# A hybrid attention and feed-forward layer on eight cores: key blocks loaded between own blocks, halo rounded ahead of the second query half, more warm-up with fill, output roundings and row reads in other places

## The chip, the cores and the metric

One Trainium2 chip, all 8 cores. Each core runs the same program on its own two query tiles of 128 rows out of 2048. The time is device microseconds of the slowest core. A profile shows for one execution what each engine did: TensorE (PE, and PEld for its weight loads), VectorE (DVE), ScalarE (ACT), GpSimd (POOL) and SyncE, whose queue issues the transfers (SP).

## The reference

One layer on x of 2048 x 1024 float32:

```python
h = rms_norm(x, norm_mix_pre)
qa, ka, va, qd, kd, vd = split(h @ w_in)          # 512, 128, 128, 512, 512, 512 columns
out_a = sliding-window attention, 8 query heads on 2 key heads, window 128, a sink per head
out_b = differential attention: 4 heads, each softmax 0 - lam * softmax 1 over all earlier chunks,
        times v (128 wide), then rms_norm per head * subln
x = x + rms_norm(concat(out_a, out_b) @ w_out, norm_mix_post)
h = rms_norm(x, norm_ffn_pre)
x = x + rms_norm((silu(h @ w_gate) * (h @ w_up)) @ w_down, norm_ffn_post)     # d_ff 2816
```

Queries and keys are rotated (rope) before the scores.

## The kernel before

**Precision.** Every weight product is three TensorE passes (`product`, L1401 to L1403): each operand is held as a rounded part "hi" and a remainder "lo", and hi*hi, hi*lo and lo*hi are added. So each block of weights or tokens that arrives needs a rounding (`hi_...`, as a rule on ScalarE) and then a remainder (`lo_...`, as a rule on VectorE) before TensorE can use it.

**Order.** The program is written out by hand: every engine runs its own list in order, and semaphores join the lists. An instruction that waits holds up everything behind it on its engine. All weight and token loads are issued by SyncE (SP), in one list with waits of its own.

**Own stage.** TensorE first runs transposes of the identity (`warm_up`, L1409) and then projects the core's two query tiles with the 24 "own blocks": 8 of differential queries, 8 of window queries (512 columns each), 8 of window keys and values (256 columns, `own_kva`). The own blocks pass through a ring of 12 buffers: SP issues block u + 12 (`load_own`, L478) when TensorE has used block u. The two token tiles of the queries come in halves (`load_own_x`). Behind all own blocks SP issues the 16 key/value blocks (`load_kvw`, L481: units 0 to 7 key weights, 8 to 15 value weights), which stay in memory, and then the halo tile, the 128 earlier tokens that the window attention needs. Units 0 to 11 are rounded by ScalarE (`hi_kvw`, L696), 12 to 15 by POOL (L591), and VectorE makes all 16 remainders (`lo_kvw`, L1014). Between them ScalarE copies the two halves of the rotated queries (`hi_q`), and rounds the halo (`hi_x(HALO)`, L673); POOL makes the halo's remainder (`lo_halo`, L597).

**Key stage.** For each of the 16 token tiles (`project(i, v)`), TensorE computes keys (v = 0) and values (v = 1), 24 passes each. VectorE and POOL rotate the keys (`rope_parts`, `rope_sum`), TensorE transposes them (`turn`, L1446), ScalarE keeps the rounded part (`hi_k`, L724) and VectorE the remainder (`lo_k`, L1076); ScalarE copies the values (`copy_v`, L738). The halo's own product stands behind the values of tile 0. The window attention (`swa`) is interleaved. The last two tiles overlap with the first scores.

**Attention.** 8 items: 4 heads times 2 query tiles (slot 0 with 8 key tiles, slot 1 with 16). TensorE makes scores two items ahead (`score`, L1533); VectorE takes the row maximum (`top_of`, L1130 and L1132) and ScalarE the exponential (`exp_unit`, L777). VectorE combines the two maps in two or three pieces (`combine`, L1161); TensorE turns the result (`turn_a`, L1542, one bank), ScalarE copies it (`copy_a`, L785), TensorE multiplies with the values (`attend`, L1558). VectorE reads the finished row (`o_read_of`, L1168), ScalarE squares it (`o_square`), POOL normalizes it (`o_scale`, L612), TensorE turns it (`o_turn`, L1567), ScalarE rounds (`o_hi`, L796) and VectorE takes the remainder (`o_lo`, L1174). In the same stretch the first blocks of the output weights are rounded (`hi_tail`, L803 and L805) with remainders by POOL (`lo_early`, blocks 0 to 3) or VectorE (`lo_tail`), and the first output products (`out_project`) run between the attention products of items 6 and 7.

**Tail.** Output projection, norm, feed-forward and the last norm, with weights through a ring of 16; the change leaves it as it is.

Of the kernel before, what the change touches and what calls it, by code (L numbers as in the profile page):

```python
# [33 lines left out]
TILES = S // P  # L34
# [32 lines left out]
KV_BY_POOL = 12  # L67
# [12 lines left out]
WARM_UP = 20  # L80
# [50 lines left out]
def out_units_beside(k, n):  # L131

    if k < ITEMS - 2:
        return []
    if k == ITEMS - 2:
        return [EARLY, EARLY + 1] if n == 1 else []
    first = EARLY + 2 + 2 * n
    return [first, first + 1]
# [26 lines left out]
def build_program():  # L165
# [132 lines left out]
    kvw_hi_late = sem("kvw_hi_late")  # L298
# [159 lines left out]
    with nc.Block() as block_:  # L458
        @block_.sync
        def _(sp):  # L460
# [60 lines left out]
            for n in range(KV_UNITS):  # L521
                load_kvw(n)
# [48 lines left out]
        def _(pool):  # L571
# [17 lines left out]
            def hi_kvw(n):  # L589
                pool.wait_ge(kvw_loaded[n], 16)  # L590
                pool.tensor_scalar(wkv_hi[:, n // KC, n % KC, :], wkv_raw[:, n // KC, n % KC, :],  # L591
                                   g_mix_col[:, n % KC:n % KC + 1], 1.0, ALU.mult, ALU.mult).then_inc(kvw_hi_late, 1)

# [48 lines left out]
            for n in range(KV_BY_POOL, KV_UNITS):  # L642
                hi_kvw(n)
# [25 lines left out]
        def _(act):  # L669
# [189 lines left out]
            for n in range(KC):  # L859
                hi_kvw(n)  # L860
            hi_q(0)
            for n in range(KC, KV_BY_POOL):
                hi_kvw(n)
            hi_q(1)
            hi_x(HALO)
# [32 lines left out]
            first, second = units_of(0), units_of(1)  # L898
            exp_unit(0, *first[0])
            hi_k(TILES - 1)  # L900
            exp_unit(0, *first[1])
            copy_v(TILES - 2)
# [5 lines left out]
            for k in range(ITEMS):  # L908
                later = units_of(k + 2) if k + 2 < ITEMS else []
                for n, (group, _) in enumerate(groups_of(k)):  # L910
                    if k == ITEMS - 2 and n == 0:
                        exp_unit(k + 1, *units_of(k + 1)[3])
                    copy_a(group)
                    for u in out_units_beside(k, n):
                        hi_tail(u)

                    if slot_of(k) == 0 and n == 0 and k < ITEMS - 2:
                        exp_unit(k + 1, *units_of(k + 1)[3])
                    elif slot_of(k) == 0 and later:
                        exp_unit(k + 2, *later[0])  # L920
                    elif slot_of(k) == 1 and n == 0 and k + 1 < ITEMS:
                        exp_unit(k + 1, *units_of(k + 1)[1])
                    elif slot_of(k) == 1 and later:
                        exp_unit(k + 2, *later[n - 1])
                    if n == 0 and k == 0:
                        mix_hi_of(1)
                    if n == 0 and k >= 1:
                        o_square(k - 1)
                    if n == 3 and k in (1, 3):
                        for u in range(k - 1, k + 1):  # L930
                            hi_tail(u)
                if k >= 1:
                    o_hi(k - 1)
            for u in range(OUT_UNITS - 2, OUT_UNITS):
                hi_tail(u)
# [50 lines left out]
        def _(dve):  # L986
# [21 lines left out]
            def lo_kvw(n):  # L1008
                v, c = divmod(n, KC)
                if n < KV_BY_POOL:  # L1010
                    dve.wait_ge(kvw_hi_done, n + 1)
                else:
                    dve.wait_ge(kvw_hi_late, n - KV_BY_POOL + 1)
# [259 lines left out]
            for i in range(TILES):  # L1273
# [6 lines left out]
                if i == TILES - 1:  # L1280
                    top_of(0, *first[0])
                elif i == TILES - 2:
                    lo_x(i + 1)
# [20 lines left out]
            rope_sum_last()  # L1304
            top_of(0, *first[1])
            lo_k(TILES - 1)
# [3 lines left out]
            top_of(1, *second[1], last=False)  # L1310
            top_of(1, *second[0], last=True)
# [4 lines left out]
            for k in range(ITEMS):  # L1316
                if k >= 1:
                    o_read_of(k - 1)
                later = units_of(k + 2) if k + 2 < ITEMS else []
                if slot_of(k) == 0:  # L1320
                    if k == ITEMS - 2:
                        for u in out_units_beside(k, 0):
                            lo_tail(u)
# [8 lines left out]
                    if k + 1 < ITEMS:  # L1332
                        combine(k + 1, 2)
# [11 lines left out]
                for n in range(1 if k == ITEMS - 2 else 0, len(groups_of(k))):  # L1345
                    for u in out_units_beside(k, n):
                        lo_tail(u)
                if k >= 1:
                    o_lo(k - 1)
            o_read_of(ITEMS - 1)  # L1350
            for u in range(OUT_UNITS - 2, OUT_UNITS):
                lo_tail(u)
# [45 lines left out]
        def _(pe):  # L1398
# [6 lines left out]
            def warm_up():  # L1405


                for _ in range(WARM_UP):
# [241 lines left out]
            for u in range(2 * KC):  # L1650
                own(u)
            own_kva(0)
# [42 lines left out]
            pe.wait_ge(rope_parted, job_of(last) + 1)  # L1695
            score(0, *first[1])
            project(end, 0, KC // 2, KC)
            project(last, 1, 0, KC // 2)
            turn(job_of(end))
            project(last, 1, KC // 2, KC)  # L1700
# [9 lines left out]
            for k in range(ITEMS):  # L1710
# [4 lines left out]
                for n, (group, tile) in enumerate(groups):  # L1715
                    turn_a(k, group, tile)
                    if n >= 1:
# [3 lines left out]
                    if k == ITEMS - 1 or (k == ITEMS - 2 and n == 0):  # L1721

                        c = 1 + n + (k - (ITEMS - 2))
                        out_project(0, c, c + 1)
                attend(k, *groups[-1])
                if k >= 1:
# [136 lines left out]
```

## Time and profile before

| | us |
|---|---|
| runs, fastest, median, slowest of 3 | 529.64, 544.27, 576.74 |
| profiled execution | 530.12 |
| its span, slowest core (2) | 528.5 |
| spans of the eight cores | 523.6 to 528.5 |
| TensorE busy | 510.9 (97%), 2515 instructions |
| VectorE, ScalarE, POOL busy | 308.5 (58%), 268.0 (51%), 81.8 (15%) |
| the three lines of `product` in the chain that ended last | 24% each |
| transfers | 71.43 MB, mean 135 GB/s |

The profile is of one execution; unless a row says otherwise it is core 2's, and times are counted from the span's start. A busy TensorE is not TensorE at its peak, since products are pipelined: the distance from one start to the next tells its pace. The granted clock of a stretch is a share of 2.4 GHz.

### The profile page before, as it was taken

The numbers are of one execution on the slowest core, as the hardware profiler recorded it, in microseconds if no ns is written. First come the engines' busy times: TensorE is split into PE (matmuls) and PEld (weight loads), VectorE is DVE, ScalarE is ACT, GpSimd is POOL, SyncE is SP. The second block draws the span as 40 slices with busy tenths as digits, with TensorE's granted clock in tenths as the row PEclk, the third lists the DMA queues.
The fourth block names the chain that finished last, engine by engine and source line by source line (L and its number), as shares of the span: only waits on it lengthen the run. The fifth ranks groups of instructions, "written<-read, shape, count | busy, mean of one in ns | idle before, by whom it ended". The sixth has DMA issues, their size and how long they took to land.

```text
span 528.5 us, 8424 instructions; the slowest of 8 cores (523.6 to 528.5 us)
## 1 busy us (share of the span) xinstructions
PE 510.9 (97%) x2515; PEld 416.6 (79%) x2523; DVE 308.5 (58%) x505; ACT 268.0 (51%) x490; POOL 81.8 (15%) x113
## 2 busy tenths in 40 slices
PE   6999899999999999999999999999999999999995
PEld 5886787877878888877777887878888888888884
DVE  3687756743743433357777866756557564467514
ACT  4667536563542222234677675755827447056421
POOL 1023442432321221100021332100000000000001
PEclk8899999999999999999999999999999999999998
DMA  8989425343211111200200195849777676656602
GB/s 219 309 190 308 147 73 184 104 145 124 85 46 47 45 46 45 84 7 1 79 2 2 25 271 199 225 103 308 200 187 187 180 191 186 193 168 184 195 32 80
DMA packets 36469, 71.43 MB, mean 135 GB/s; under 512 B 4037, under 2 KB 7621, under 8 KB 36426
## 3 DMA queue, kind: packets, MB, share of 16 engines
q1 hardware_dynamic: 36426, 70.90, 46.3%
q8 instruction: 22, 0.36, 0.3%
q14 instruction: 21, 0.17, 0.1%
HBM read 69.83 MB, written 1.05 MB: 134 GB/s over the span
## 4 chain that ended last, share of the span: by engine, by line
PE 85%; DMA 4%; DVE 3%; issue 2%; ACT 2%; SPq 2%; POOL 1%; DVEq 0%; POOLq 0%; ACTq 0%
PE ps L1401 24%; PE ps L1403 24%; PE ps L1402 24%; PE ps L1533 3%; PE ps L1558 3%; DMA halo_raw<-xt 2%; SPq L481 2%; PE ps L1446 2%; PE ps L1542 1%; DMA xt_raw<-xt 1%; PE ps L1629 1%; PE ps L1487 1%; PE ps L1509 1%; DVE tops L1132 1%; PE ps L1499 1%
## 5 line engine op out<-in xcount | busy, mean ns | idle before, releaser
L1401 PE MATMUL ps<-wkv_hi,xt_hi 128*128 128x512 f32 x256 | 103.1, 403 | 1.0 <-DVE wkv_lo L1014 0.9
L1403 PE MATMUL ps<-wkv_hi,xt_lo 128*128 128x512 f32 x256 | 100.1, 391 | 0.0
L1402 PE MATMUL ps<-wkv_lo,xt_hi 128*128 128x512 f32 x256 | 99.9, 390 | 0.0
L1187 DVE SCALAR_TENSOR_TENSOR ring_lo<-ring_raw,first_block,ring_hi 128x512 fp32r<-128x512 f32 x96 | 66.5, 748 | 16.1 <-ACT ring_hi L805 15.8
L1401 PE MATMUL ps<-ring_hi,h_hi 128*128 128x512 f32 x176 | 69.0, 392 | 0.0
L1403 PE MATMUL ps<-ring_hi,h_lo 128*128 128x512 f32 x176 | 68.6, 390 | 0.0
L1402 PE MATMUL ps<-ring_lo,h_hi 128*128 128x512 f32 x176 | 68.5, 389 | 0.0
L805 ACT ACTIVATE ring_hi<-ring_raw,first_block 128x512 fp32r<-128x512 f32 x96 | 62.3, 720 | 12.1 <-DMA ring_raw<-w_gu 12.0
L1076 DVE TENSOR_TENSOR keys<-ps,keys 64x512 fp32r<-64x512 f32 x32 | 22.1, 690 | 71.8 <-ACT keys L724 71.6
L1401 PEld LDWEIGHTS ps<-wkv_hi,xt_hi 128*128 128x128 f32 x256 | 48.1, 188 | 14.7 <-issue 5.2
L1403 PEld LDWEIGHTS ps<-wkv_hi,xt_lo 128*128 128x128 f32 x256 | 48.0, 188 | 10.5
L1402 PEld LDWEIGHTS ps<-wkv_lo,xt_hi 128*128 128x128 f32 x256 | 48.2, 188 | 8.8
L603 POOL TENSOR_TENSOR rope_c<-rope_c,rope_s 128x512 f32<-128x512 f32 (+1 forms) x19 | 33.0, 1739 | 110.1 <-DVE rope_s L1046 104.3
L724 ACT ACTIVATE keys<-ps 64x512 fp32r<-64x512 f32 x32 | 18.9, 591 | 39.2 <-PE ps L1446 39.0
L1401 PEld LDWEIGHTS ps<-ring_hi,h_hi 128*128 128x128 f32 x176 | 33.0, 188 | 7.2 <-issue 0.4
L1403 PEld LDWEIGHTS ps<-ring_hi,h_lo 128*128 128x128 f32 x176 | 33.0, 188 | 7.0
L1402 PEld LDWEIGHTS ps<-ring_lo,h_hi 128*128 128x128 f32 x176 | 33.1, 188 | 6.6
L1185 DVE TENSOR_TENSOR ring_lo<-ring_raw,ring_hi 128x512 fp32r<-128x512 f32 x48 | 30.5, 689 | 12.6 <-ACT ring_hi L803 12.5
L738 ACT ACTIVATE values<-ps,rstd 128x512 f32<-128x512 f32 x16 | 10.9, 684 | 47.6 <-PE ps L1403 47.6
L1401 PE MATMUL ps<-ring_hi,gt_hi 128*128 128x512 f32 x88 | 34.4, 391 | 0.0
L1403 PE MATMUL ps<-ring_hi,gt_lo 128*128 128x512 f32 x88 | 34.3, 389 | 0.0
L1402 PE MATMUL ps<-ring_lo,gt_hi 128*128 128x512 f32 x88 | 34.2, 389 | 0.0
(168 smaller groups left out, 855.6 us busy)
## 6 DMA issues: line engine op xcount, KB each, us to landing
ring_raw<-w_gu SPq DMA_DIRECT2D x88, 256.0 KB, 3.6
ring_raw<-w_down SPq DMA_DIRECT2D x44, 256.0 KB, 3.7
xn_sb<-xn SPq DMA_DIRECT2D x17, 512.0 KB, 6.4
xt_raw<-xt SPq DMA_DIRECT2D x14, 512.0 KB, 4.0
ring_raw<-w_out SPq DMA_DIRECT2D x12, 256.0 KB, 8.0
own_raw<-w_qa SPq DMA_DIRECT2D x8, 256.0 KB, 9.4
wkv_raw<-w_kd SPq DMA_DIRECT2D x8, 256.0 KB, 5.8
wkv_raw<-w_vd SPq DMA_DIRECT2D x8, 256.0 KB, 10.6
```

Source lines behind the costliest of these rows:

```text
L603: pool.tensor_tensor(rope_c[:, j % 2, 0:width], rope_c[:, j % 2, 0:width], swapped_of(j)[:, 0:width], ALU.add)\
L724: last = act.activation(keys[0:HD, POS[i], e::2, :], src[e * HD:(e + 1) * HD], ACT.Copy)
L738: act.activation(values[:, POS[i], :], ps[:, v_bank(i), :], ACT.Copy, scale=rstd[:, i:i + 1])\
L805: act.activation(hi, raw, ACT.Copy, scale=gain).then_inc(tail_hi_done, 1)
L1076: last = dve.tensor_tensor(keys[HD:P, POS[i], e::2, :], src[e * HD:(e + 1) * HD], keys[0:HD, POS[i], e::2, :].bitcast(F32), ALU.subtract)
L1185: dve.tensor_tensor(lo, raw, hi.bitcast(F32), ALU.subtract).then_inc(tail_split, 1)
L1187: dve.scalar_tensor_tensor(lo, raw, gain, hi.bitcast(F32), ALU.mult, ALU.subtract).then_inc(tail_split, 1)
L1401: pe.matmul(to, a_hi, b_hi, start=first, stop=False)
L1402: pe.matmul(to, a_hi, b_lo, start=False, stop=False)
L1403: return pe.matmul(to, a_lo, b_hi, start=False, stop=last)
L1533: last = pe.matmul(ps[:, b + n, :].rearrange("p (a n) -> p a n", n=P), qs[:, s, a, 2 * head + m, :], keys[:, pos:pos + 4, 2 * head + m, :] ...
L1558: last = pe.matmul(ps[:, O_BANK, 0:VD], at[:, group % 3, a, :], values[:, tile + a, head * VD:(head + 1) * VD], start=(tile + a == 0), sto ...
```

## The change

The loads of key/value blocks 0 to 3 are issued by SP behind own blocks 14 to 17, one each; the other twelve stay behind the own blocks. POOL rounds no key/value blocks any more: ScalarE rounds all 16, with the first query half behind unit 11 and the halo ahead of the second query half. The warm-up has 28 transposes instead of 20, and 8 and 4 more are run behind own blocks 0 and 1. At the end of the key stage ScalarE rounds tile 15 and copies the values of tile 14 ahead of two exponentials, VectorE's first maximum moves behind the last rotation, and TensorE finishes the keys of tile 15 ahead of a score. In the attention the roundings of output blocks 0 to 3 go to items 0, 1, 3 and 5; even items' rows are read ahead of the third combination, with the remainder of the row before; row 5 is turned in item 7; in item 7 the output products stand ahead of `attend` and the roundings of output blocks 6 to 15 are spread anew.

```diff
--- before.py
+++ after.py
@@ -64,7 +64,8 @@
 KV_UNITS = 2 * KC
-KV_BY_POOL = 12
+KV_BESIDE = 2 * KC - 2
+KV_EARLY = KC // 2
 JOBS_BEFORE = 7
@@ -77,7 +78,8 @@
 LAST_BY_SLOT = 4
-WARM_UP = 20
+WARM_UP = 28
+FILL = (8, 4)
@@ -133,9 +135,8 @@
     if k == ITEMS - 2:
-        return [EARLY, EARLY + 1] if n == 1 else []
-    first = EARLY + 2 + 2 * n
-    return [first, first + 1]
+        return [4, 5] if n == 1 else []
+    return ([6, 7], [8, 9, 10], [11, 12, 13], [14, 15])[n]
@@ -295,7 +296,6 @@
     kvw_loaded, kvw_hi_done, kvw_split = sems("kvw_loaded", KV_UNITS), sem("kvw_hi_done"), sem("kvw_split")
-    kvw_hi_late = sem("kvw_hi_late")
     rope_loaded, rope_q_loaded = sems("rope_loaded", 3), sem("rope_q_loaded")
@@ -518,7 +518,9 @@
                     sp.dma_start(rope_q[:, :, :], rope_q_in.rearrange("s p n -> p s n")).then_inc(rope_q_loaded, 16)
-            for n in range(KV_UNITS):
+                if 0 <= u - KV_BESIDE < KV_EARLY:
+                    load_kvw(u - KV_BESIDE)
+            for n in range(KV_EARLY, KV_UNITS):
                 load_kvw(n)
@@ -586,11 +588,6 @@
-            def hi_kvw(n):
-                pool.wait_ge(kvw_loaded[n], 16)
-                pool.tensor_scalar(wkv_hi[:, n // KC, n % KC, :], wkv_raw[:, n // KC, n % KC, :],
-                                   g_mix_col[:, n % KC:n % KC + 1], 1.0, ALU.mult, ALU.mult).then_inc(kvw_hi_late, 1)
             def lo_halo():
@@ -639,8 +636,6 @@
             rope_sum(1)
-            for n in range(KV_BY_POOL, KV_UNITS):
-                hi_kvw(n)
             lo_halo()
@@ -856,13 +851,13 @@
                     square((u - OWN_RING) // 2)
-            for n in range(KC):
+            for n in range(KC + KC // 2):
                 hi_kvw(n)
             hi_q(0)
-            for n in range(KC, KV_BY_POOL):
+            for n in range(KC + KC // 2, KV_UNITS):
                 hi_kvw(n)
+            hi_x(HALO)
             hi_q(1)
-            hi_x(HALO)
             square(2)
@@ -896,10 +891,10 @@
             first, second = units_of(0), units_of(1)
+            hi_k(TILES - 1)
             exp_unit(0, *first[0])
-            hi_k(TILES - 1)
+            copy_v(TILES - 2)
             exp_unit(0, *first[1])
-            copy_v(TILES - 2)
             mix_hi_of(0)
@@ -910,9 +905,17 @@
                         exp_unit(k + 1, *units_of(k + 1)[3])
+                    if k == ITEMS - 1 and n == 0:
+                        for u in out_units_beside(k, n):
+                            hi_tail(u)
                     copy_a(group)
-                    for u in out_units_beside(k, n):
-                        hi_tail(u)
+                    if k < ITEMS - 1 or n >= 1:
+                        for u in out_units_beside(k, n):
+                            hi_tail(u)
+                    if k == ITEMS - 1 and n == 0:
+                        o_hi(k - 2)
+                    if n == 3 and k < ITEMS - 1:
+                        hi_tail((k + 1) // 2)
@@ -926,13 +929,10 @@
                         o_square(k - 1)
-                    if n == 3 and k in (1, 3):
-                        for u in range(k - 1, k + 1):
-                            hi_tail(u)
-                if k >= 1:
+                if k == 0:
+                    hi_tail(0)
+                if k >= 1 and k != ITEMS - 2:
                     o_hi(k - 1)
-            for u in range(OUT_UNITS - 2, OUT_UNITS):
-                hi_tail(u)
             o_square(ITEMS - 1)
@@ -1007,10 +1007,7 @@
                 v, c = divmod(n, KC)
-                if n < KV_BY_POOL:
-                    dve.wait_ge(kvw_hi_done, n + 1)
-                else:
-                    dve.wait_ge(kvw_hi_late, n - KV_BY_POOL + 1)
+                dve.wait_ge(kvw_hi_done, n + 1)
                 dve.scalar_tensor_tensor(wkv_lo[:, v, c, :], wkv_raw[:, v, c, :], g_mix_col[:, c:c + 1],
@@ -1277,9 +1274,7 @@
                     lo_k(i - 1)
-                if i == TILES - 1:
-                    top_of(0, *first[0])
-                elif i == TILES - 2:
+                if i == TILES - 2:
                     lo_x(i + 1)
@@ -1302,25 +1297,23 @@
             rope_sum_last()
+            top_of(0, *first[0])
+            lo_k(TILES - 1)
             top_of(0, *first[1])
-            lo_k(TILES - 1)
+            top_of(1, *second[1], last=False)
+            top_of(1, *second[0], last=True)
             dve.wait_ge(lam_step, 5)
...
             combine(0, 0)
-            top_of(1, *second[1], last=False)
-            top_of(1, *second[0], last=True)
             combine(0, 1)
...
             for k in range(ITEMS):
-                if k >= 1:
+                if k == 1 or (slot_of(k) == 0 and k >= 2):
                     o_read_of(k - 1)
...
                 if slot_of(k) == 0:
-                    if k == ITEMS - 2:
-                        for u in out_units_beside(k, 0):
-                            lo_tail(u)
                     for unit in later[0:1]:
@@ -1329,8 +1322,17 @@
                         top_of(k + 2, *unit)
-                    if k + 1 < ITEMS:
-                        combine(k + 1, 2)
+                    if k == ITEMS - 2:
+                        for u in out_units_beside(k, 1):
+                            lo_tail(u)
+                        o_read_of(k)
+                        for u in out_units_beside(k + 1, 0):
+                            lo_tail(u)
+                    if k >= 2:
+                        o_lo(k - 1)
+                    if 2 <= k < ITEMS - 2:
+                        o_read_of(k)
+                    combine(k + 1, 2)
                 else:
@@ -1342,14 +1344,13 @@
                     mix_lo_of(1)
-                for n in range(1 if k == ITEMS - 2 else 0, len(groups_of(k))):
-                    for u in out_units_beside(k, n):
-                        lo_tail(u)
-                if k >= 1:
+                if k == ITEMS - 1:
+                    for n in range(1, len(groups_of(k))):
+                        for u in out_units_beside(k, n):
+                            lo_tail(u)
+                if slot_of(k) == 1:
                     o_lo(k - 1)
             o_read_of(ITEMS - 1)
-            for u in range(OUT_UNITS - 2, OUT_UNITS):
-                lo_tail(u)
             for u in range(OUT_UNITS + 0, OUT_UNITS + 2):
@@ -1402,10 +1403,10 @@
-            def warm_up():
-                for _ in range(WARM_UP):
+            def warm_up(count=WARM_UP):
+                for _ in range(count):
                     pe.transpose(ps[:, O_BANK, 0:P], ident[:, :], ident[:, :])
@@ -1649,6 +1650,8 @@
                 own(u)
+                if u < len(FILL):
+                    warm_up(FILL[u])
             own_kva(0)
@@ -1693,11 +1696,11 @@
             pe.wait_ge(rope_parted, job_of(last) + 1)
+            project(end, 0, KC // 2, KC)
             score(0, *first[1])
-            project(end, 0, KC // 2, KC)
-            project(last, 1, 0, KC // 2)
+            project(last, 1, 0, 2)
             turn(job_of(end))
-            project(last, 1, KC // 2, KC)
+            project(last, 1, 2, KC)
             pe.wait_ge(turned_read, JOBS_BEFORE + TILES)
@@ -1714,16 +1717,19 @@
                     turn_a(k, group, tile)
+                    if k == ITEMS - 1:
+                        out_project(0, 2 + n, 3 + n)
                     if n >= 1:
...
                         score(k + 2, *unit)
-                    if k == ITEMS - 1 or (k == ITEMS - 2 and n == 0):
-                        c = 1 + n + (k - (ITEMS - 2))
-                        out_project(0, c, c + 1)
+                    if k == ITEMS - 2 and n == 0:
+                        out_project(0, 1, 2)
+                    if k == ITEMS - 1 and n == 0:
+                        pe.wait_ge(o_read, k)
+                        o_turn(k - 2)
                 attend(k, *groups[-1])
-                if k >= 1:
+                if k >= 1 and k != ITEMS - 2:
                     o_turn(k - 1)
```

## Rows read from the trace of the kernel before

**Rows 1.** Span and mean granted TensorE clock of cores 1 and 2.
```profile
core 1: 523.6 us, clock 0.999
core 2: 528.5 us, clock 0.990
```
**Rows 2.** What TensorE waited for: total us, times, longest.
```profile
PE ps L1401 <- DVE xt_lo L998: 3.3, 2, 2.2
...
PE ps L1401 <- POOL halo_lo L597: 1.5, 1, 1.5
PE ps L1567 <- POOL o_norm L612: 1.3, 2, 0.8
PE ps L1542 <- ACT at L785: 1.3, 3, 0.7
PE ps L1401 <- DVE wkv_lo L1014: 0.9, 4, 0.4
...
PE ps L1533 <- DVE keys L1076: 0.3, 1, 0.3
```
**Rows 3.** TensorE in order of time, own stage: start, duration, what, [idle before].
```profile
1.95 4.17 PE L1409 MATMUL ps<-ident 128*128 128x128 f32 x20 [1.95 <-POOL half L633]
...
10.31 0.77 PE L1401 MATMUL ps<-own_hi,xt_hi 128*128 128x512 f32 x1 [2.25 <-DVE xt_lo L998]
...
14.71 0.63 PE L1402 MATMUL ps<-own_lo,xt_hi 128*128 128x512 f32 x1
15.14 0.63 PE L1403 MATMUL ps<-own_hi,xt_lo 128*128 128x512 f32 x1
```
**Rows 4.** Chain of waits: start, us, what; four warm transposes, and one early rounding.
```profile
59.39 0.44 PE ps L1446 x4
...
270.75 0.62 ACT early_hi L803
```
**Rows 5.** Busy time by stretch, cores 2, 0, 2; last: PEclk, DMA share, GB/s.
```profile
12.00:14.00 2.00, 2.00 (x6) 1.52 (x6) 1.25 (x3) 1.77 (x3) 0.00 (x0) 0.50 0.98 333
...
53.00:55.00 2.00, 2.00 (x11) 1.96 (x10) 1.96 (x4) 0.00 (x0) 1.18 (x1) 0.55 0.28 57
...
25.00:30.00 5.00, 5.00 (x23) 4.13 (x22) 3.28 (x7) 4.25 (x11) 1.57 (x5) 1.00 0.63 160
```
**Rows 6.** The page's DMA issues: count, KB each, us to landing.
```profile
own_raw<-w_qa SPq DMA_DIRECT2D x8, 256.0 KB, 9.4
```
**Rows 7.** The SP queue in order of time: issue of the last own blocks.
```profile
19.38 9.85 SPq L478 DMA_DIRECT2D own_raw<-w_kva x8
```
**Rows 8.** VectorE, ScalarE and POOL in order of time, 31 to 55 us.
```profile
31.13 4.28 DVE L1005 SCALAR_TENSOR_TENSOR own_lo<-own_raw,first_block,own_hi 128x256 fp32r<-128x256 f32 x8
35.34 2.86 DVE L1014 SCALAR_TENSOR_TENSOR wkv_lo<-wkv_raw,first_block,wkv_hi 128x512 fp32r<-128x512 f32 x4
...
51.68 1.06 ACT L673 ACTIVATE halo_hi<-halo_raw 128x1024 fp32r<-128x1024 f32 x1 [1.54 <-DMA halo_raw<-xt]
...
52.95 2.38 POOL L597 TENSOR_TENSOR halo_lo<-halo_raw,halo_hi 128x1024 fp32r<-128x1024 f32 x1 [1.21 <-ACT halo_hi L673]
```
**Rows 9.** TensorE in order of time, tile 0 and the halo.
```profile
40.72 0.40 PE L1401 MATMUL ps<-wkv_hi,xt_hi 128*128 128x512 f32 x1
40.95 0.40 PE L1402 MATMUL ps<-wkv_lo,xt_hi 128*128 128x512 f32 x1
...
55.58 0.35 PE L1401 MATMUL ps<-own_hi,halo_hi 128*128 128x256 f32 x1 [1.52 <-POOL halo_lo L597]
...
58.53 0.40 PE L1401 MATMUL ps<-wkv_hi,xt_hi 128*128 128x512 f32 x1
```
**Rows 10.** VectorE and ScalarE in order of time, end of item 4.
```profile
292.40 1.21 DVE L1130 TENSOR_REDUCE bias<-ps 128x1 f32<-128x1024 f32 x1
293.54 1.27 DVE L1161 SCALAR_TENSOR_TENSOR probs_b<-probs_b,factor 128x1024 f32<-128x1024 f32 x1
...
293.03 0.28 ACT L796 ACTIVATE mix_hi<-ps 128x128 fp32r<-128x128 f32 x1 [1.17 <-PE ps L1567]
```

## Prediction

> **What bounds the kernel now.** I read the spans of all cores first: there the reader is to see that the slowest core, 2, is 4.9 us behind core 1, whose mean clock is higher [rows 1]. The sum below is made on core 2. Then what TensorE waited for [rows 2]: few waits, all short, some 10 us together, so TensorE's stream sets the end, and only what shortens that stream or its waits can gain. The timeline of the start shows a second loss: after a wait of 2.25 us for the second query tile, products start 0.43 us apart (14.71, 15.14) where later ones start 0.23 us apart (40.72, 40.95) [rows 3, 9]. The table by stretches has a granted clock of 0.50 there, the level of 1.2 GHz [rows 5]; 13 products from 10.31 to 15.56 lose about 0.2 us each, 2.6 us. Last I read the stretch from 40.72, where the key and value products of tile 0 begin, to 58.53, where those of tile 1 begin [rows 9]. It lasts 17.8 us. Its work is 48 products at 0.23 (11.0 us) and 24 half-width ones from 55.58 to 58.53 (2.95 us), 14.0 together, so 3.8 us are stalls: the remainders of the value blocks, and the halo. The waits name them with 0.9 and 1.5 us [rows 2]; the rest is the slow start after each. From 58.53 core 2 needs 470.0 us more, and core 1 reaches its own end 4.9 us sooner, so what is gained ahead of 58.53 reaches the end.
>
> The profiled execution took 530.12 us, a span of 528.5 and 1.6 around it. The runs shown have 529.64, 544.27 (the median) and 576.74: my sum is made against the profiled one, near the fastest, and does not claim anything about the scatter.
>
> **Warm-up and fill.** Twenty transposes run from 1.95 to 6.12 [rows 3], 0.21 us each at the low clock; warm ones take 0.11 (four in 0.44 [rows 4]). Eight more end between 7.0 and 7.8, where the first product started at 7.1; the product after it waits for data until 10.31, so they cost nothing on this core. The fill adds 8 transposes behind own block 0 and 4 behind block 1, on the path: 1.3 us warm, 2.5 us at the low clock. What they can bring back is the 2.6 us above. I take the clock as held, since core 1 with its shorter waits kept it: -1.3. Ends: -2.6 (fill wholly inside waits) and +2.5.
>
> **Key blocks between own blocks.** On the SP queue the eight loads of the key/value weights of the own projection take from 19.38 to 29.23 to issue [rows 7], each waiting for TensorE to give a buffer back, and all sixteen blocks of the streamed weights stand behind them. Meanwhile the DMA share falls to 0.63 between 25 and 30 us [rows 5]. Four blocks of 256 KB now go into that hole: at the 333 GB/s of the row at 12 us [rows 5] they are 3.1 us of transfer, so everything behind them, the halo last, lands 3.1 us earlier, and 1.3 more if TensorE gives its buffers back that much sooner. The price: the first of them stands ahead of own block 15 and delays it by 0.8 us. Behind that rounding ScalarE has the square of tile 1, VectorE the rotations of the query halves and then the eight remainders that took 31.13 to 35.41 [rows 8]. They now end at 36.2; the last own product follows at 36.6, then 0.9 us of transposes and 24 half products (2.9), so the key products start at 40.35 instead of 40.72. Of the 1.3 us only **0.4** comes through here.
>
> **Four roundings from POOL to ScalarE, halo ahead of the second query half.** VectorE's sixteen remainders at 0.715 us (four in 2.86 [rows 8]) end at 36.2 + 11.4 = 47.6; the last is needed at 50.7 (40.35 + 15 x 0.69), so the waits of the value products go. ScalarE finishes rounding 16 some 0.7 us before VectorE's remainder, at 46.9. Then the halo: 1.06 on ScalarE, 0.2 of handing over, 2.38 on POOL [rows 8] give 50.5. TensorE wants it at 51.4. The halo's data, at 51.6 before, must be there by 47.8; 51.6 - 3.1 gives 48.5, with the 1.3 it is 47.2. So the halo's stall ends between 0 and 0.7; I leave 0.2. The second query half now waits 1.1 us for the halo on ScalarE; its remainder on VectorE comes after two rotations and is not yet wanted. Removed: 3.6 of 3.8. Together with the 0.4: **-4.0** ahead of 58.53. Ends: -5.3 (clock gain comes through whole) and -1.5.
>
> **Around the last key tile.** ScalarE's rounding of tile 15 and the copy of value tile 14 go ahead of the first two exponentials, VectorE's maximum of the first unit goes behind the rotation, and TensorE finishes the keys of tile 15 ahead of a score. The wait of 0.3 us for the last remainder [rows 2] goes. Behind the copy stands the second exponential, and the third score of item 1 wants its bank; the copy waits for the value products, so that score may wait in turn by about as much as was won. I take -0.3, ends -0.7 and +0.5.
>
> **Early output roundings.** Items 1 and 3 each ended with two of them in a row on ScalarE, 0.62 us each [rows 4], ahead of the next item's copy that TensorE waits for: 1.3 us in three waits [rows 2]. One is now set into each of items 0, 1, 3 and 5. In items 3 and 5 it stands ahead of an exponential whose maximum is not there yet, which covers it. I take -1.1. POOL's remainder of the last one stands behind it; the output product that reads it comes two microseconds later.
>
> **Row reads and the last two items.** TensorE waited 1.3 us in two places for the normed row from POOL [rows 2]. The turn of row 5 is moved into item 7 and behind other products, and the last roundings come ahead of the copies, so that the last square comes earlier: -1.3. For it VectorE reads item k's row and takes the remainder of row k-1 ahead of the third combination of item k+1; behind them stand that combination and the next maxima. The combination is 1.27 us [rows 10] and is wanted some 4 us into the next item. With slow starts after waits in the proportion seen above (3.8 us lost for 2.4 waited), 2.7 of waits could be worth 4.3. I take **-3.0** for these three parts, ends -4.3 and 0.
>
> **Sum.** 528.5 - 4.0 - 3.0 = 521.5, and 1.6 around it: 523.1. I say 523.0.
>
> **Rivals.**
> *The clock falls all the same* on the slowest core. Its wait for the second tile stays, and only the idle before it is filled. Then 2.5 of fill and the 2.6 lost both stand, 3.8 more than forecast in the own stage; there the remainders leave 1.1 of slack, and part of the warm-up still helps. About +1.8: 524.8. Chance 0.18.
>
> *The key blocks starve the own stage.* If the own loads come late by all four blocks, 3.1 us instead of 0.8, the remainders end at 38.5 and the key products start 2.3 later. TensorE then idles as core 0 did at the halo, where the granted clock was 0.55 [rows 5]; as at the start that costs 2.6. Time 527.9. For it: own loads took 9.4 us to land [rows 6], so there is a queue. Against: TensorE is behind its data by then. Chance 0.12. The Trainium skill, "DMA: Bandwidth & Descriptors", section "Queues, rings and completion order", says that each DMA engine takes descriptors in ring order; by that rule this rival is the truer case, and the 9.4 us agree with it.
>
> *The attention keeps its waits:* another exponential or copy is late where the roundings stood. The stretch gives 0.5 instead of 3.0: 525.5. Chance 0.12.
>
> *Slower than before: VectorE stands still at the end of items 2, 4 and 6.* It now waits for ScalarE's rounding of row k-1, and so for the end of the item on TensorE, with the combination of 1.27 us behind it. In item 4 the rounding ended at 293.31 and the maximum ahead of it at 293.61 [rows 10], 0.3 us in hand. If TensorE's turn of the row comes over 0.3 us later than that against VectorE, the combination and the maxima of the next item go late by up to 1.9 us, scores and exponentials after them, three times: +5.7. With no gain in the attention, and the lower end of 1.5 for the first stage, 530.1 - 1.5 + 5.7 = 534.3. Chance 0.06.
>
> **How the numbers follow.** The forecast has 0.52. Its own bounds reach down to 523.0 less 1.3 (own stage) and 1.3 (attention), and some: 519.8. Upward the first three rivals end at 527.9; with the halo's 0.5 in hand, 528.2. Outside lie the slower rival and parts of the forecast's and the second rival's tails, under 0.2. Two per cent, about what a measurement of this kernel can tell from no change, is 10.6 us: faster means below 519.5, 0.07, which needs the forecast's terms all at their good ends; slower means above 540.7, where two rivals would have to meet, 0.03. The rest, 0.90, is the same.
>
> **What would show it.** Right: granted clock 1.00 from 8 us on; the share of DMA above 0.9 from 25 to 30; the key products near 40.4; no idle before the halo products; tile 1 starting near 54.5 and 467 from there to the end; no wait for the normed row. Wrong: a clock of 0.5 after the fill, own products waiting for own remainders after 25 us, idle before the third combination on VectorE, or a wait for an exponential where the copies had been.

## The result, and the profile after

The changed kernel takes **525.72 us** (median of four runs, 525.42 to 526.38). Its ratio to the kernel before is 0.990, interval 0.988 to 0.992: faster by 1.0%, where 1.3% was forecast (523.0 against 530.12). Run again beside the experiments it took 526.57, ratio 0.990 (0.988 to 0.992). The ratios leave disturbed runs out, so they stand against runs of before at 529.6 to 533.0, not against the 544.27 of its table.

The profiled execution took 526.38, a span of 524.7 on core 0. Spans and granted clock of the changed kernel's cores:

```profile
core 0: 524.7 us, clock 0.997
...
core 2: 521.2 us, clock 0.996
...
core 6: 520.6 us, clock 0.999
```

Core 2, for which the sum was made, ends within 0.3 us of the sum, 521.5 forecast and 521.2 measured (against 528.5 [rows 1]), but by two misses that cancel: it starts tile 1 at 52.87 where the sum has 54.5, and needs 468.3 from there where the sum has 467. The time is set by another core, 3.5 us behind it. That core is a different one from run to run: in the three other runs cores 7, 5 and 6 were last, 1.8 to 2.9 us behind the middle of the eight.

The stretches, from the starts of TensorE's instructions on all eight cores, as medians with the slowest core in brackets where the cores differ:

| stretch, us | before | after | forecast | measured |
|---|---|---|---|---|
| start to key products of tile 0 | 40.06 (40.72) | 39.93 (42.20) | -0.4 | -0.1 (+1.5) |
| start to tile 1 | 57.30 (58.53) | 53.78 (56.29) | -4.0 | -3.5 (-2.2) |
| tile 1 to the first turn of the attention | 194.70 | 194.27 | -0.3 | -0.4 |
| first turn to the first output product | 49.96 | 50.27 | -1.1 | +0.3 |
| output products of the mixing | 33.23 | 31.50 | -1.3 | -1.7 |
| from there to the end | 192.19 | 192.18 | 0 | 0 |

**The start.** TensorE of the changed kernel in order of time, core 2 (start, duration, what, idle before); it answers to [rows 9]:

```profile
38.87 0.40 PE L1402 MATMUL ps<-wkv_hi,xt_hi 128*128 128x512 f32 x1
...
49.92 0.36 PE L1402 MATMUL ps<-own_hi,halo_hi 128*128 128x256 f32 x1
...
52.87 0.40 PE L1402 MATMUL ps<-wkv_hi,xt_hi 128*128 128x512 f32 x1
```

From the key products to tile 1 it is 14.00 us, the bare work that the prediction counted, in place of 17.8: no stall is left. Core 0 does that stretch in 14.09. It lost its time ahead of it:

```profile
14.23 0.39 PE L1404 MATMUL ps<-own_hi,xt_lo 128*128 128x512 f32 x1
17.46 0.47 PE L1402 MATMUL ps<-own_hi,xt_hi 128*128 128x512 f32 x1 [2.85 <-DVE own_lo L1005]
...
34.88 0.36 PE L1402 MATMUL ps<-own_hi,xt_hi 128*128 128x256 f32 x1 [0.46 <-DVE own_lo L1005]
...
38.01 0.36 PE L1402 MATMUL ps<-own_hi,xt_hi 128*128 128x256 f32 x1 [0.56 <-DVE own_lo L1005]
...
42.20 0.40 PE L1402 MATMUL ps<-wkv_hi,xt_hi 128*128 128x512 f32 x1
```

The first idle is for one own block that landed late; the later ones wait for the remainders of the last own blocks. The chain of waits of that core (start, us, what) names the loads behind both:

```profile
5.00 10.55 DMA own_raw<-w_dq
...
28.71 7.98 DMA own_raw<-w_kva
```

The late block is no work of the key blocks: it was issued at 5.00, and SP of this core issued the first key block only at 13.94:

```profile
13.94 1.26 SPq L481 DMA_DIRECT2D wkv_raw<-w_kd  x1
```

**The attention.** What TensorE of core 2 waited for (total us, times, longest), in answer to [rows 2]:

```profile
PE ps L1534 <- ACT probs_b L772: 2.2, 3, 1.4
...
PE ps L1543 <- ACT at L780: 0.2, 1, 0.2
```

The waits for the copies are 0.2 in place of 1.3, and those for the normed row, the halo and the value remainders are gone. Instead, exponentials are waited for, 2.2 us where before 0.4 stood, 1.4 of it at one place.

### The profile page after: what moved, and what is told of

It is laid out like the page before. It is cut to its first block, busy times and chain, and to the rows that moved or that the text cites. A ratio compares the mean times of both kernels' runs of the same rounds, so it can differ in the third digit from the quotient of the medians.

```text
span 524.7 us, 8473 instructions; the slowest of 8 cores (520.6 to 524.7 us)
## 1 busy us (share of the span) xinstructions
PE 509.6 (97%) x2543; PEld 417.5 (80%) x2543; DVE 307.3 (59%) x505; ACT 270.1 (51%) x494; POOL 77.1 (15%) x109
## 4 chain that ended last, share of the span: by engine, by line
PE 91%; DMA 4%; DVE 2%; issue 1%; ACT 1%; SPq 1%; DVEq 0%; POOLq 0%; POOL 0%; ACTq 0%
PE ps L1402 26%; PE ps L1404 25%; PE ps L1403 25%; PE ps L1559 4%; PE ps L1534 3%; DMA own_raw<-w_dq 2%; PE ps L1447 2%; PE ps L1543 2%; DMA own_raw<-w_kva 2%; PE ps L1532 1%; PE ps L1630 1%; PE ps L1488 1%; PE ps L1510 1%; PE ps L1500 1%; DVE tops L1129 0%
```

## The experiments

**Order of the row reads.** In items 2 and 4 the third combination goes ahead of the remainder and the row read again.

```diff
+                    if k < ITEMS - 2:
+                        combine(k + 1, 2)
                     if k >= 2:
                         o_lo(k - 1)
                     if 2 <= k < ITEMS - 2:
                         o_read_of(k)
-                    combine(k + 1, 2)
+                    if k == ITEMS - 2:
+                        combine(k + 1, 2)
```

> The changed kernel with one thing undone: in items 2 and 4 VectorE again combines the third piece first, and takes the remainder of row k-1 and reads row k behind it. The stretch from the first turn of item 0 to the first output product lasted 49.9 us before and 50.3 in the changed kernel. Theory 1 (VectorE's list of maxima ends this stretch, whatever the order of the small reads, and a combination slowed by POOL costs 1 us of it): 50.2 to 50.4, and the wait of 1.6 us for an exponential in item 5 stays. Theory 2 (the reads ahead of the combination hold VectorE up): that wait falls to 0.3 or less and the stretch to 48.7 to 49.0.

**POOL's early remainders moved.** They stand ahead of a row's norm, where POOL is idle.

```diff
+                for u in {1: (0, 1), 3: (2,), 5: (3,)}.get(k, ()):
+                    lo_early(u)
                 o_scale(k)
-                if 1 <= k <= EARLY:
-                    lo_early(k - 1)
```

> The changed kernel with one thing moved: POOL makes the remainders of output blocks 0 to 3 ahead of the norms of rows 1, 1, 3 and 5, right behind their roundings, and no longer behind the norms of rows 1 to 4. In the changed kernel one of them (1.7 us) runs beside VectorE's second combination of item 5, which takes 1.75 us instead of 0.75. Theory 1 (this meeting costs VectorE 1.0 us, and VectorE ends the stretch): the combination takes 0.75 to 0.9, the wait for an exponential in item 5 falls from 1.6 to 0.5, and the stretch of the attention from 50.3 to 49.2. Theory 2 (the order of the reads, or ScalarE, ends it): 50.2 to 50.4.

Both take the attention stretch to the same value: 49.28 and 49.26 us on the median core (50.27 with the change as it is; the eight cores differ by 0.05). Their one time each was 523.45 and 525.24, too few to rank them. The second has what its first theory named (49.2, and the longest wait for an exponential is 0.4); the first has the stretch of neither of its theories. The second does it without touching the read order, so that order by itself is not the cost. The changed kernel's core 2 shows what is. VectorE, then POOL, then TensorE:

```profile
283.91 0.22 DVE L1153 SCALAR_TENSOR_TENSOR factor<-recip,neg_lam,row_sum 128x1 f32<-128x1 f32 x1
284.24 2.52 DVE L1158 SCALAR_TENSOR_TENSOR probs_b<-probs_b,factor 128x512 f32<-128x512 f32 x2
286.68 1.21 DVE L1127 TENSOR_REDUCE bias<-ps 128x1 f32<-128x1024 f32 x1
```

```profile
284.17 0.38 POOL L609 TENSOR_SCALAR o_norm<-o_row,o_rstd 128x128 f32<-128x128 f32 x1 [0.24 <-POOL o_rstd L584]
284.51 1.70 POOL L615 TENSOR_TENSOR early_lo<-early_raw,early_hi 128x512 fp32r<-128x512 f32 x1
```

```profile
293.59 0.81 PE L1534 MATMUL ps<-keys,qs 128*128 128x512 f32 x2 [1.42 <-ACT probs_b L772]
```

Two combinations take 2.52 us; the second alone is 1.75 (from 285.01). POOL's remainder stands across both, and takes 1.70. The same two with the reads behind, VectorE and POOL of core 2:

```profile
283.80 1.53 DVE L1158 SCALAR_TENSOR_TENSOR probs_b<-probs_b,factor 128x512 f32<-128x512 f32 x2
```

```profile
283.88 0.91 POOL L609 TENSOR_SCALAR o_norm<-o_row,o_rstd 128x128 f32<-128x128 f32 x1 [0.24 <-POOL o_rstd L584]
284.76 1.72 POOL L615 TENSOR_TENSOR early_lo<-early_raw,early_hi 128x512 fp32r<-128x512 f32 x1
```

Here the combination starts 0.08 us ahead of the norm. The norm is the one that stretches (0.91 in place of 0.38), the remainder falls into the second combination and no longer between the two, and these take 1.53. In the changed kernel the norm started 0.07 us ahead of the combination, and its remainder then began inside the first piece and held up the second. With the remainder moved, each of its four instances takes 1.27 to 1.29 us and the two combinations 1.51:

```profile
284.76 1.51 DVE L1158 SCALAR_TENSOR_TENSOR probs_b<-probs_b,factor 128x512 f32<-128x512 f32 x2
```

So the instruction that comes second waits until the first is done: 1.70 is about 0.43 of waiting and 1.27 of work, 1.75 about 1.0 and 0.75. Below, a meeting is a place where POOL's remainder holds up the second combination in this way. The Trainium skill, "SBUF — State Buffer", section "SBUF: two separate sides", says that a VectorE instruction with two SBUF inputs and a GpSimd instruction that reads SBUF take a shared pair of ports as a lock, for a whole instruction, whoever starts first. The traces agree, with the 1.70 and the 1.75.

**Roundings back in pairs.** The four early output roundings go back behind items 1 and 3, two each; the rest as changed.

```diff
-                    if n == 3 and k < ITEMS - 1:
-                        hi_tail((k + 1) // 2)
...
-                if k == 0:
-                    hi_tail(0)
...
+                    if n == 3 and k in (1, 3):
+                        for u in range(k - 1, k + 1):
+                            hi_tail(u)
```

> The changed kernel with the roundings of output blocks 0 to 3 back in pairs at the end of items 1 and 3. Prediction's term (one rounding per item is worth 1.1 us): the attention stretch gets 1.1 us longer, 51.4. Theory 1 (the exponentials behind VectorE's maxima are next in line, so that the gain came back as another wait): waits for the copy of 0.5 and 0.9 us return, those for exponentials shrink by as much, and the stretch is 49.9 to 50.4.

The stretch is 49.81 (one time, 525.14), better than the change by 0.46, with the copies' waits back (total, times, longest on core 2):

```profile
PE ps L1542 <- ACT at L780: 1.1, 3, 0.6
PE ps L1533 <- ACT probs_b L772: 0.4, 1, 0.4
```

There is no meeting in this run. Moving the roundings is therefore worth 0.5 (49.81 to 49.27), not 1.1, and only where POOL does not meet VectorE: without the meeting exponentials are still waited for, 1.0 to 1.1 us in place of 0.4. As the change has it, the meeting costs 1.0.

**No early key blocks.** All sixteen streamed blocks stand behind the own blocks again (`KV_EARLY = 0`).

> The changed kernel with all sixteen key and value blocks loaded behind the own blocks again. In the changed kernel the key products of tile 0 start at 38.5 to 42.2 us over the cores and those of tile 1 at 52.3 to 56.3 (before: 38.3 to 40.7 and 53.5 to 58.5). Theory 1 (the early blocks end the halo's wait and delay the last own blocks, for a net gain): key products start 0.5 to 1.5 us sooner, but the halo's wait of 0.5 to 2 us is back and tile 1 starts at 53.5 to 56; time 525 to 527, the median core's span 0.5 to 1 us longer. Theory 2 (with the roundings shared anew and the halo ahead, the early blocks only cost): tile 1 starts 0.5 to 1.5 us sooner on the median core, time 524 to 525.

The time was 527.94, ratio 0.992 (0.989 to 0.994). The key products start 0.7 to 1.2 us sooner than with the change, the halo's products 12.2 us behind them in place of 11.0, and the slowest core reaches tile 1 at 58.24 in place of 56.29 and 56.91. So the early key blocks are worth 1 to 2 us, and by the slowest core; on the median core they gain nothing that shows (54.13 against 53.78 and 54.79). The intervals of the ratios overlap, and four of the eleven times are no longer than 526.5.

What they gain on the slow cores is the halo: from key products to tile 1 core 6 took 16.3 us, where core 0 of the changed kernel took 14.09. They are not what makes a core late at the key products. Without them cores 0 and 6 start these at 42.30 and 41.95, as late as core 0 with them (42.20), behind waits of 2.71 and 1.97 us for an early own block. The load in the chain of waits, and TensorE, of core 0:

```profile
5.13 10.57 DMA own_raw<-w_dq
```

```profile
17.62 0.47 PE L1402 MATMUL ps<-own_hi,xt_hi 128*128 128x512 f32 x1 [2.71 <-DVE own_lo L1005]
```

**No fill.** `WARM_UP = 20`, `FILL = ()`.

> Warm-up of 20 transposes and no fill, everything else as changed. Theory 1 (the fill holds the clock): on some cores the granted clock falls to 0.5 in the own stage as it did before the change (two of the middle cores' spans then 1 to 2.5 us longer), the start of tile 1 of the slowest core moves from about 56 to 57 or 58, and the time is 526.5 to 528.5. Theory 2 (the own stage is set by its data, the fill costs its own 1.3 us and brings nothing at the key products): key products start as early or up to 0.5 us earlier, time 524.5 to 526. The granted clock from 8 to 20 us tells them apart.

The time was 525.36, ratio 0.988 (0.986 to 0.990): the second theory's value, with the clock of the first.

**Neither.** Both edits together.

> Neither fill nor early key blocks; the four value roundings on ScalarE and the halo ahead of the second query half stay. So far the halo's data landed at 46 to 47 us (median core) with both, without the fill and without the early key blocks, against 49.1 before. Theory 1 (each of the two alone keeps the transfers going, so that either can stand in for the other): without both the halo lands at 48.5 to 49.5 again, the halo products start 13 us behind the key products, and tile 1 of the median core starts at 55.5 to 57. Theory 2 (the halo lands earlier for another reason, as the roundings that were moved): it lands at 46 to 47 as in the others, and tile 1 starts near 54.

Medians of the eight cores, us:

| kernel | last own block landed | its remainder done | key products | halo landed | tile 1 (slowest) | time, runs |
|---|---|---|---|---|---|---|
| before | 32.15 | 34.36 | 40.06 | 49.08 | 57.30 (58.53) | 529.4 to 534.1 |
| changed | 33.89 | 35.60 | 39.93 | 45.90 | 53.78 (56.29) | 525.72, 4 |
| changed, again | 34.31 | 36.11 | 40.43 | 47.17 | 54.79 (56.91) | 526.57, 4 |
| no early key blocks | 30.08 | 34.80 | 39.22 | 46.93 | 54.13 (58.24) | 527.94, 11 |
| no fill | 33.90 | 35.83 | 40.16 | 46.72 | 54.25 (54.62) | 525.36, 4 |
| neither | 31.92 | 34.87 | 39.78 | 48.85 | 56.17 (58.58) | 528.61, 1 |

The fill does hold the clock. Core 6 without it, and core 5 of the changed kernel's second run (busy times of PE, PEld, DVE, ACT, POOL, then granted clock, DMA share, GB/s):

```profile
12.00:14.00 2.00, 2.00 (x6) 1.52 (x6) 1.47 (x3) 1.58 (x3) 0.00 (x0) 0.50 1.05 396
14.00:16.00 2.00, 2.00 (x6) 1.55 (x5) 1.60 (x4) 1.44 (x2) 0.00 (x0) 0.50 1.02 293
...
30.00:35.00 5.00, 5.00 (x27) 4.26 (x26) 5.00 (x11) 3.23 (x8) 3.10 (x3) 1.00 0.92 222
```

```profile
12.00:14.00 2.00, 2.00 (x12) 1.68 (x11) 1.06 (x2) 1.33 (x3) 0.00 (x0) 1.00 0.92 298
...
30.00:35.00 5.00, 2.92 (x13) 1.78 (x11) 5.00 (x9) 3.76 (x9) 3.38 (x4) 1.00 0.89 250
35.00:38.00 3.00, 2.61 (x12) 2.64 (x13) 3.00 (x8) 2.31 (x5) 0.00 (x0) 0.53 0.97 269
```

But beside the early key blocks it brings nothing: without it the last own remainder is done as early (35.83 against 35.60 and 36.11), and the key products start as early (40.16 against 39.93 and 40.43). Where the early key blocks are left out too, the last own block lands sooner with the fill (30.08 against 31.92) and the key products start 0.6 us sooner (39.22 against 39.78), about the difference between the two runs of the changed kernel. Where the remainders set the key products (in the changed kernel, and without the fill) they follow 4.3 us behind the last one (medians), whatever TensorE did before. With the fill, TensorE is only sooner at a wait between 30 and 35 us, and on core 5 of the second run, where it was busy for 2.92 of the 5 us, the clock fell after it. What stays is that with either edit alone the halo lands at 46.7 to 46.9, and with neither at 48.85, 13.7 us stand between key products and halo's, and the wait for the halo is back. On the median core they stand in for each other. On the slowest one profile each has tile 1 at 58.24 with the fill alone and 54.62 with the key blocks alone, which is too few to say the same.

**Roundings on POOL again.** Value blocks 12 to 15 on POOL and the halo behind the second query half, as before; the rest as changed.

> The four last value blocks are rounded by POOL again and the halo behind the second query half, as before the change; the key blocks stay between the own blocks. Theory 1 (as the prediction's sum has it: both edits are needed to be rid of the stalls): key products to the halo products 12.5 to 13.5 us in place of 11.0, tile 1 starts 1.5 to 2.5 us later. Theory 2 (the earlier landing alone did it): 11.0 to 11.4, tile 1 as in the changed kernel.

Key products to halo products took 12.46 us (11.01 and 10.91 with the change as it is), tile 1 started at 56.13 on the median core (53.78 and 54.79), and TensorE of core 3 waited 1.7 us for one value remainder. So these edits carry 1.5 of the start's gain, the lower end of what was expected; the time was 529.31. The run showed more than it was made for. The attention took 51.21 us, with two meetings; the second one is that of the changed kernel, the first is in item 3 (VectorE and POOL, core 3):

```profile
273.56 2.45 DVE L1170 SCALAR_TENSOR_TENSOR probs_b<-probs_b,factor 128x512 f32<-128x512 f32 x2
```

```profile
273.42 0.37 POOL L616 TENSOR_SCALAR o_norm<-o_row,o_rstd 128x128 f32<-128x128 f32 x1 [0.18 <-POOL o_rstd L586]
273.76 1.70 POOL L622 TENSOR_TENSOR early_lo<-early_raw,early_hi 128x512 fp32r<-128x512 f32 x1
```

In the changed kernel the norm at that place came second and took 0.84, and the combinations were not held up. None, one and two meetings go with 49.27, 50.27 and 51.21: a microsecond each, decided by which of two instructions starts first by a tenth. Why POOL came sooner here is not settled.

**Versions that keep the gains.** Reads behind with the key blocks after own blocks 18 to 21 (`KV_BESIDE = 2 * KC + 2`); reads behind without fill; and reads behind alone, once more.

> Two edits: the row read and remainder stand behind the third combination in items 2 and 4 (as in the earlier run with the reads behind), and the four key blocks go behind own blocks 18 to 21 in place of 14 to 17. Theory 1: the own loads of the key/value weights were late because the key blocks went in ahead of them, so first own key/value product to key products of tile 0 falls from 7.9 to about 6.9 us, the halo products stay at 11.0 behind the key products, and tile 1 starts 0.7 to 1.0 sooner on the middle core; with the 1.0 of the attention (49.3 in place of 50.3) the time is 523.5 to 524.2. Theory 2: the queue is full by then anyway, and what the own loads gain the key blocks lose: 11.0 becomes 11.6 to 12, tile 1 starts where it did, and only the 1.0 of the attention is left: 524.5 to 525.

> The row reads behind the third combination (attention 49.3 us in place of 50.3 in the earlier run of that edit) and no fill (525.4 in the earlier run, with the slowest core 0.9 us above the median core in place of 2.0). Theory 1: the two gains lie in different stages and add up: 524.2 to 524.6, and 0.2 to 0.4 us below the run beside it that has the fill. Theory 2: the fill's spread was chance, and the kernel with the fill is as fast or faster: both 524 to 525.

> The row reads behind the third combination, the fill kept: the kernel seen before with one time of 523.45, now to have its time over more runs. Theory 1 (the slowest core of the start decides, about 2 us behind the median core with the fill): 524.3 to 525.3, the attention 49.3 on every core. Theory 2 (it is faster than that, as the one time says): 523 to 524.

They took 525.36, 525.28 and 525.43, ratios 0.988, 0.989 and 0.988, each interval 0.002 to 0.003 to either side; the attention 49.25 to 49.26 in all. Later key blocks brought no sooner key products (41.06; the last own block landed at 35.09), so the first theory failed there; the halo's products did not move back either (11.15 us behind, where the second had 11.6 to 12). The 523.45 of the reads behind alone did not come back. The gains of reads and fill did not add up, and the narrow spread of the cores without fill did not come back: with the reads behind and no fill the slowest core was 1.7 to 3.6 us behind the middle. The three are 0.3 to 1.3 us below the changed kernel's two medians, and cannot be told apart.

## Why the prediction was right or wrong

**The sum was made on core 2, and came out there by luck; the time came from another core.** On core 2 the gain ahead of tile 1 was 5.66 us (58.53 to 52.87) where 4.0 was forecast, and from there to the end it needed 1.3 us more than the sum has. The step that failed first is "what is gained ahead of 58.53 reaches the end": the gain of one core was credited to the slowest of eight. It is 5.66 us on core 2, 3.5 on the median core and 2.2 on the slowest, where tile 1 starts at 56.29 in place of 54.5.

The one delay of the own loads that the prediction named is that of the key blocks ahead of them, 0.8 us, with 3.1 as a rival. On the median core the last own block lands at 33.89 and 34.31 with them. In the kernel before it landed at 32.15, so it is 1.7 to 2.2 later; against the kernels without early key blocks it is 3.8 to 4.2 later with the fill (30.08) and 2.0 without (31.92 to 33.90), so the 0.8 was too small. Little of it came through. The last own remainder ended 1.2 us later than before (34.36 to 35.60), but TensorE had been that much behind: it began the key products 5.5 us after that remainder before and 4.3 after. The Trainium skill, "DMA: Bandwidth & Descriptors", section "Queues, rings and completion order", whose rule on ring order the prediction cited for that rival, fits: on core 2 a key block issued at 14.22 landed at 24.86, and the own block issued behind it at 15.24 landed at 25.80.

The slowest core is late for something that the prediction had no term for. On core 0 it is 2.85 us for an own block issued before any key block, with 1.0 more for the last own remainders, and the kernel without early key blocks has such a wait on two cores. On core 5, the last one when the changed kernel ran again, there is none; there TensorE waited 1.65 and 0.82 us for the last own remainders and the clock fell after it, as in the prediction's rival of the starved own stage, and the key products came at 43.13. Over all profiles the slowest core starts its key products 0.6 to 3.9 us behind the median one in the nine with fill, and 0.5 to 1.7 in the four without, which may be chance: no run tests it. Why one core's loads lag in each run is open.

**The clock:** it held, as forecast, on every core of the profiled execution, 0.50 at 12 us [rows 5] becoming 1.00. But its worth, 0.4 at the key products, is not there: the kernel without the fill has them at the same time. That the first transposes ran at the low clock is read from their pace alone, 0.21 us against 0.11; the profile gives a granted clock of 1.00 there.

**Stalls of tile 0:** forecast 3.6 of 3.8, measured 3.8 on core 2. The halo was expected at 47.2 to 48.5 on core 2 and landed at 45.3 there (45.9 and 47.2 on the median core of the two runs). The cause was told as the key blocks in a hole of the transfers; the runs show that on the median core the fill does as much.

**Around the last key tile:** -0.3 forecast, -0.4 measured. **Row reads and the last two items:** -1.3 and -1.7, the normed row's waits gone. No run undoes either of these by itself, so their sizes are read from the stretches alone.

**Early output roundings:** here the mechanism failed, the second step to do so. The copies' waits went, 1.1 of them, but the next in line, an exponential behind a maximum behind two combinations, was late by more (0.4 to 2.2 us). Some 0.6 of that is there without any meeting; the rest comes from POOL's remainder, which the prediction let follow the rounding at no price, and which met the combinations. -1.1 became +0.3, and -0.7 with POOL's remainder moved. The wait for an exponential where the copies had been is one of the prediction's own signs of being wrong, and so are the waits of own products for own remainders after 25 us (0.24 on core 2, 0.46 and 0.56 on core 0). The prediction's rival "the attention keeps its waits" named this and gave 525.5 for it, near the measured 525.72, but in part by luck: of the 3.4 us by which the profiled execution exceeded the forecast, 1.8 are the slowest core's start (56.29 against 54.5), which is no part of that rival. From tile 1 to the end: 467 forecast, 468.28 measured, 467.3 without the meeting.

**The slower rival** did not come: with POOL's remainder moved and the read order as changed, the stretch was as short (49.26) as with the reads behind the combination (49.28), so VectorE's waits there cost TensorE nothing.

## What to carry to other kernels

Make the sum for the slowest of the cores after the change, not for the one that was slowest before: where a stage is close to its transfers another core can be last from run to run, and a gain read on one core can overstate what is left. A load put ahead of others delays these; how much of that shows is set by how far their reader was behind. When a wait is taken away, name the next chain in line and how much slack it has; here 0.6 of the 1.1 us came back as its wait. And look at what POOL and VectorE do at the same time: where both read SBUF, here a combination with two inputs and a subtraction, the second comer waits for the first to end, and that falls on whatever chain it is in.

## What the runs showed of the hardware

A POOL subtraction of 128x512 takes 1.27 to 1.29 us alone and 1.70 to 1.72 beside a combination; a combination of 128x512 takes 0.74 to 0.75 alone and 0.79 to 0.87 or 1.75 beside POOL, and a norm of 128x128 0.37 to 0.38, or 0.82 to 0.91 as the second comer. A lead of 0.07 us decides which. A clock kept at 1.00 through the own stage fell to 0.53 in the stretch from 35 to 38 us, after waits, on core 5 of the changed kernel's second run. The core that ends last changes from run to run of one kernel: 0, 7, 5, 6 in four runs, 1.8 to 2.9 us behind the middle of the eight.
